# Hybrid decoder layer on eight cores: one load of the token rows, masks made on GpSimd, eight late weight slots, stores in long rows

## What was changed

- The token rows are loaded once, by feature tile, after chunks 4 to 7, into a room of their own, and serve for the squares (eight half sums after chunks 10 and 12, added on VectorE) and for the attention sum. The high parts of x move into the "early" room, the keys into the room of `mix`.
- The two mask loads go. A table of about 80 KB comes, and GpSimd makes the masks from it by adding and comparing token positions, after the low-rank product; the factor 1/16 moves into the exponentials. GpSimd also clears the attention rows.
- The eight banks of the key block are emptied by both engines, the two of head 3 first.
- Gate, log and decay tasks stand one to five chunks later in the lists.
- Eight more slots for weights after the last v block: five that rotate and three single-use ones; both slots of the "early" room come together.
- The rows of z are stored from `z`, 2 KB a row, as soon as z is there; y in two stores of 64 rows by 1024 columns and one of the 4 sampled rows, the last issued by ScalarE. Eight constants share one semaphore.

The core of the diff:

```diff
+ONCE2, SPARE2 = 3, 5
+LATE = RAW + SPARE + ONCE + MORE + LAST
...
-    comes += [("ms", f"e{HEADS - 1}", FIRST["cc"]), ("ms", f"ax{KT - 1}", AX_FIRST + KT - 1)]
+    comes += [("ms", f"e{HEADS - 1}", FIRST["cc"]), ("ms", f"e{HEADS - 1}", FIRST["cc"])]
     comes += [("used", last_chunk("cv") + 1, last_chunk("cv") + 1 + j) for j in range(LAST)]
+    comes += [("used", last_chunk("v1") + 1, last_chunk("v1") + 1 + j // 4) for j in range(ONCE2 + SPARE2)]
...
-            for j, done, n in ((0, "y_scaled_a", 1), (2, "y_scaled_v", 1), (1, "y_scaled_a", 2), (3, "y_scaled_v", 2)):
-                sp.wait_ge(s[done], n)
-                sp.dma_start(t["y"][:, j * W:(j + 1) * W], y_out[:, j * W:(j + 1) * W]).then_inc(y_stored, 16)
+            for done, cols in (("y_scaled_v", slice(2 * W, D)), ("y_scaled_a", slice(0, 2 * W))):
+                sp.wait_ge(s[done], 2)
+                sp.dma_start(t["y"][0:C, cols], y_out[0:C, cols]).then_inc(y_stored, 16)
...
-            g.wait_ge(s["lo_ready"], 2)
+            g.wait_ge(s["lo_ready"], 6)
...
-            for i in range(NT):
-                g.wait_ge(s["lo_ready"], 2 * i + 4)
-                g.dma_start(sq_in[i], t["x_tok"][i]).then_inc(load[f"sq{i}"], 16)
+            g.dma_start(tab[:], t["tab"]).then_inc(load["tab"], 16)
+            for i, n in enumerate((10, 12, 14, 16)):
+                g.wait_ge(s["lo_ready"], n)
+                k0, k1 = X_PARTS[i]
+                g.dma_start(x_tok[:, k0:k1], t["x_tiles"][:, k0:k1]).then_inc(load[f"xtok{i}"], 16)
...
-            g.wait_ge(s["ss_tok"], NT)
-            g.dma_start(mfac[:], t["m_fac"]).then_inc(load["mfac"], 16)
-            g.dma_start(ufac[:], t["u_fac"]).then_inc(load["ufac"], 16)
-
-            g.wait_ge(s["own_hi"], 2)
-            g.wait_ge(s["alr_mm"], 1)
-            for i, (k0, k1) in enumerate(X_PARTS):
-                g.dma_start(x_tok[:, k0:k1], t["x_tiles"][:, k0:k1]).then_inc(load[f"xtok{i}"], 16)
+            g.wait_ge(load["tab"], 16)
+            g.wait_ge(s["alr_mm"], 1)
+            g.wait_ge(s["own_hi"], 2)
+            iota = tab[:, 0:C].unsqueeze(1).to_broadcast([P, NCORES, C])
+            at = C
+            for n, fac in enumerate((ufac, mfac)):
+                start = tab[:, at:at + NCORES].unsqueeze(2).to_broadcast([P, NCORES, C])
+                col = cols_at[:, n, :]
+                g.tensor_tensor(col.rearrange("p (g j) -> p g j", g=NCORES), iota, start, ALU.add).then_inc(s["masks_made"], 1)
+                g.wait_ge(s["masks_made"], (NT + 1) * n + 1)
+                for i in range(NT):
+                    pos = tab[:, at + NCORES + i:at + NCORES + i + 1]
+                    g.tensor_scalar(fac[:, i, :], col, pos, None, ALU.is_lt).then_inc(s["masks_made"], 1)
+                at += NCORES + NT
+            g.wait_ge(s["masks_made"], 2 * NT + 2)
+            g.tensor_copy(mfac[C:P, NT - 1, TP - C:TP], tab[C:P, at:at + C]).then_inc(s["masks_made"], 1)
+            g.wait_ge(s["masks_made"], 2 * NT + 3)
+            g.wait_ge(s["std_own"], 1)
+            g.memset(atk[:, :, 0:256], 0.0).then_inc(s["at_zero"], 1)
...
-            g.wait_ge(s["zp_done"], 1)
-            g.dma_start(t["conv_p"], zp[:, :, C:C + 2]).then_inc(stored, 16)
-            g.dma_start(t["conv_s"], zp[:, :, TO:TO + 2]).then_inc(stored, 16)
+            g.wait_ge(s["ms_done"], ms_n(f"ax{KT - 1}"))
+            g.dma_start(s0, t["s0"]).then_inc(load["s0"], 16)
+            g.wait_ge(s["z_done"], 1)
+            g.dma_start(t["conv_p"], z[C - 2:C, :]).then_inc(conv_stored, 16)
+            g.dma_start(t["conv_s"], z[TW - 2:TW, :]).then_inc(conv_stored, 16)
...
-                FIRST["cv"] + 2: [lambda: low_rank_gate(2), lambda: low_rank_gate(3)],
-                FIRST["cv"] + 3: [lambda: low_rank_gate(4)],
-                FIRST["q"] + 4: [short_decays],
+                FIRST["cv"] + 6: [lambda: low_rank_gate(2), lambda: low_rank_gate(3)],
+                FIRST["cv"] + 7: [lambda: low_rank_gate(4)],
+                FIRST["q"] + 5: [short_decays],
...
-                for h in range(2):
-                    for a in range(2):
-                        nc.scalar.copy(kT[:, h, a * HALF:(a + 1) * HALF], banks[2 * h + a][:, 0:HALF])\
-                            .then_inc(acc_free[2 * h + a], 1)
+                for h, a, free in ((3, 1, ms_free[1]), (0, 0, acc_free[0]), (0, 1, acc_free[1]), (2, 0, tp_free[0])):
+                    nc.scalar.copy(kT[:, h, a * HALF:(a + 1) * HALF], banks[2 * h + a][:, 0:HALF]).then_inc(free, 1)
...
+            def token_squares(i, half):
+
+                for part in ((0, 3), (1, 2))[half]:
+                    act.wait_ge(load[f"xtok{part}"], 16)
+                if half or i:
+                    act.wait_ge(s["ss_tok"], NT * half + i)
+                k0 = half * KT // 2
+                run(squares[:], x_tok[:, k0:k0 + KT // 2, i, :], ACT.Square, accum_out=SS_HALF[:, i, half:half + 1])\
+                    .then_inc(s["ss_tok"], 1)
...
-            at(3, low_rank_weights)
+            at(6, low_rank_weights)
+            at(8, own_copy)
+            at(10, k_out)
             for i in range(NT):
-                at(i + 4, token_squares, i)
-            at(8, own_copy)
-            at(9, own_squares)
-            at(9, token_std, 4, slice(0, 4))
-            at(10, k_out)
+                at(10, token_squares, i, 0)
+                at(12, token_squares, i, 1)
+            at(12, own_squares)
+            at(13, token_std, 4, slice(0, 4))
...
+                for h, a, free in ((3, 0, ms_free[0]), (1, 0, acc_free[2]), (1, 1, acc_free[3]), (2, 1, tp_free[1])):
+                    v.tensor_copy(kT[:, h, a * HALF:(a + 1) * HALF], banks[2 * h + a][:, 0:HALF]).then_inc(free, 1)
...
+                    dve.wait_ge(s["masks_made"], 2 * NT + 2)
...
-            for i, c in enumerate((4, 4, 5, 5, 6)):
+            for i, c in enumerate((6, 6, 7, 7, 8)):
                 at(FIRST["cv"] + c, gate_pre, i)
```

More of the change, by code:

```diff
@@ L149, in build @@
         load = {n: ctx.enter_context(nc.semaphore("load_" + n)) for n in LOADS}
-        raw_in = [ctx.enter_context(nc.semaphore(f"raw_in{i}")) for i in range(RAW + SPARE + ONCE + MORE + LAST)]
+        raw_in = [ctx.enter_context(nc.semaphore(f"raw_in{i}")) for i in range(LATE + ONCE2 + SPARE2)]
         stored = ctx.enter_context(nc.semaphore("stored"))
+        conv_stored = ctx.enter_context(nc.semaphore("conv_stored"))
         y_stored = ctx.enter_context(nc.semaphore("y_stored"))
@@ L166, in build @@
         spare = over(ONCE * CK * W, "raw_spare", [P, SPARE, CK * W], F32)
-        x_hi = sb("x_hi", [P, KT, TX], F32R)
+        x_tok = sb("x_rows", [P, KT, NT, P])
+        late = over(0, "raw_late", [P, ONCE2 + SPARE2, CK * W], F32)
         hid_l = over(0, "hid_l", [P, FT, TW])
@@ L205, in build @@
         prod = sb("prod", [P, 4, TW])
+        squares = over(0, "squares", [P, KT // 2, P], F32)
         q_tok = sb("q_tok", [TO, 512])
@@ L211, in build @@
         ccb = sb("ccb", [TO, 512])
+        cols_at = E[:, E_LOGA:E_LOGA + 2 * TP].rearrange("p (n t) -> p n t", n=2)
+        tab = over(0, "tab", [P, C + 2 * NCORES + 2 * NT + C], F32)
         z = sb("z", [TO, 512])
@@ L274, in raw_slot @@
             places += [partner_room[:, i, :] for i in range(LAST)]
+            places += [late[:, i, :] for i in range(ONCE2 + SPARE2)]
             holder = [a for a, b in PAIRS if slot in (a, b)][0] if r - XCH >= PAIRED else slot
@@ L786, in final_decay @@
                 bank, free, _ = ms("f")
-                run(ex[0:C, 0, :], bank[0:C, :], ACT.Exp).then_inc(s["ex_f"], 1)
+                run(ex[0:C, 0, :], bank[0:C, :], ACT.Exp, scale=1.0 / TAU).then_inc(s["ex_f"], 1)
                 act.wait_ge(s["ex_f"], 1)
@@ L1124, in k_out, with tok_sum @@
                 dve.wait_ge(s["chunk_used"], XCH)
-                for h in (3, 2):
-                    for a in range(2):
-                        free = (tp_free if h == 2 else ms_free)[a]
-                        v.tensor_copy(kT[:, h, a * HALF:(a + 1) * HALF], banks[2 * h + a][:, 0:HALF]).then_inc(free, 1)
+                for h, a, free in ((3, 0, ms_free[0]), (1, 0, acc_free[2]), (1, 1, acc_free[3]), (2, 1, tp_free[1])):
+                    v.tensor_copy(kT[:, h, a * HALF:(a + 1) * HALF], banks[2 * h + a][:, 0:HALF]).then_inc(free, 1)
+            def tok_sum():
+                dve.wait_ge(s["ss_tok"], 2 * NT)
+                v.tensor_tensor(SS_TOK.unsqueeze(2), SS_HALF[:, :, 0:1], SS_HALF[:, :, 1:2], ALU.add).then_inc(s["sum_tok"], 1)
             def tok_rstd(n, cols):
@@ L1221, in attention @@
                 dve.wait_ge(s["ms_done"], ms_n(f"at{j}"))
-                dve.wait_ge(load["masks"], 16)
+                dve.wait_ge(load["consts"], 16 * 8)
                 dve.wait_ge(s["at_zero"], 1)
@@ L1541 @@
         maps.append({n + "_in": np.ascontiguousarray(y) for n, y in {
-            "x_t": xt, "x_own": own, "x_tok": xp[order].reshape(NT, P, D),
+            "x_t": xt, "x_own": own,
```

157 lines of the change are left out of this document (82 added, 75 removed).

## What the kernel has to compute

```python
xn = rmsnorm(x, g1); q, k, v, r, a_lr, cb, cc, ch, cu, cv = split(xn @ w_in)
loga = log_sigmoid(a_lr @ w_a2 + b_a) / 16              # decay of each key feature
S_t = diag(exp(loga_t)) S_{t-1} + k_t^T v_t;  o_t = q_t S_t   # gated linear attention, 4 heads
o_gla = rms(o) * gla_g * silu(r)
z = cc * ch;  o_conv = cb * conv3(conv_buf, z)          # short convolution; its last 2 rows are outputs
o_cm = gelu(cu) * (mix_within_128(layernorm(gelu(cv))) + b)
h = x + concat[o_gla, o_conv, o_cm] @ w_out
y = rmsnorm(h + (silu(hn @ w_gate) * (hn @ w_up)) @ w_down)   # hn = rmsnorm(h, g2)
```

## Where the time went without the edit

| | us |
|---|---|
| median of 3 runs | 733.34 (731.79 to 733.54) |
| the profiled execution, its own time | 738.87 |
| its span, on core 6, the slowest | 736.9 |
| spans of the eight cores | 730.2 to 736.9 |
| mean granted TensorE clock | 0.985 to 0.992 of full speed |
| busy: PE, DVE, ACT, POOL | 673.9, 551.7, 496.4, 17.6 |
| bytes moved by DMA | 220.89 MB, mean 300 GB/s |

### Profiler output for the unedited kernel

The page is one execution under the profiler, slowest core; times in us unless marked ns, Lnnn a source line. Parts: engine busy times, 40 slices in busy tenths (PEclk is TensorE's granted clock), DMA queues, the critical chain, the costliest instruction groups (busy, mean ns, idle before and its releaser), DMA issues.

```text
span 736.9 us, 8950 instructions; the slowest of 8 cores (730.2 to 736.9 us)
## 1 busy us (share of the span) xinstructions
PE 673.9 (91%) x3290; PEld 428.2 (58%) x3290; DVE 551.7 (75%) x609; ACT 496.4 (67%) x605; POOL 17.6 (2%) x35
## 2 busy tenths in 40 slices
PE   4985999999999999989998999999999999999993
PEld 4984666688798455556554555555555555455452
DVE  5335277997797699879877887877788787777873
ACT  4456397877757878787666666666666666666663
POOL 1300100000010000000000000000000000000000
PEclk9997999999999999999999999999999999999998
DMA  8999598998798999999999999999999999999980
GB/s 256 323 248 296 169 312 272 327 268 282 252 219 105 333 307 303 340 335 342 338 336 332 332 342 337 341 335 336 338 338 340 331 336 336 332 335 338 337 281 32
DMA packets 40619, 220.89 MB, mean 300 GB/s; under 512 B 4963, under 2 KB 4964, under 8 KB 22390
## 3 DMA queue, kind: packets, MB, share of 16 engines
q1 hardware_dynamic: 37728, 206.14, 86.5%
q0 software_dynamic: 2704, 14.16, 6.6%
q10 hardware_dynamic: 144, 0.02, 0.0%
HBM read 219.15 MB, written 1.16 MB: 299 GB/s over the span
## 4 chain that ended last, share of the span: by engine, by line
DMA 50%; PE 22%; DVE 18%; ACT 6%; issue 2%; SPq 0%; ACTq 0%; DVEq 0%
DVE w_lo L1459 15%; DMA raw_spare<-w_down_in 12%; DMA early<-w_gu_in 12%; DMA raw_spare<-w_gu_in 8%; DMA raw<-w_gu_in 8%; DMA raw<-w_in_in 6%; PE bank L402 6%; PE bank L404 5%; PE bank L403 5%; ACT w_hi L1030 4%; DMA raw<-w_down_in 2%; DMA raw<-x_t_in 1%; PE bank L453 1%; PE bank L454 1%; PE bank L410 1%
## 5 line engine op out<-in xcount | busy, mean ns | idle before, releaser
L1459 DVE TENSOR_TENSOR w_lo<-raw,w_hi 128x1024 fp32r<-128x1024 f32 x153 | 183.2, 1222 | 74.8 <-ACT w_hi L1030 71.8
L1030 ACT CAST w_hi<-raw 128x1024 fp32r<-128x1024 f32 x153 | 155.9, 1046 | 79.3 <-DMA raw<-w_gu_in 26.4
L1459 DVE TENSOR_TENSOR w_lo<-raw_spare,w_hi 128x1024 fp32r<-128x1024 f32 x112 | 133.3, 1221 | 38.3 <-ACT w_hi L1030 36.7
L402 PE MATMUL bank<-w_hi,hn 128*68 128x512 f32 x352 | 142.3, 404 | 16.9 <-DVE w_lo L1459 13.8
L1030 ACT CAST w_hi<-raw_spare 128x1024 fp32r<-128x1024 f32 x112 | 113.5, 1048 | 55.3 <-DMA raw_spare<-w_gu_in 31.9
L403 PE MATMUL bank<-w_hi,hn 128*68 128x512 f32 x352 | 139.2, 396 | 0.0
L404 PE MATMUL bank<-w_lo,hn 128*68 128x512 f32 x352 | 138.9, 395 | 0.0
L402 PEld LDWEIGHTS bank<-w_hi,hn 128*68 128x68 f32 x352 | 48.7, 138 | 73.0 <-DVE w_lo L1459 33.7
L1459 DVE TENSOR_TENSOR w_lo<-raw_partner,w_hi 128x1024 fp32r<-128x1024 f32 x61 | 73.1, 1222 | 23.7 <-ACT w_hi L1030 22.2
L1030 ACT CAST w_hi<-raw_partner 128x1024 fp32r<-128x1024 f32 x61 | 62.1, 1046 | 28.1 <-DMA raw_partner<-w_gu_in 13.3
L402 PE MATMUL bank<-w_hi,hid_h 128*68 128x512 f32 x176 | 70.8, 402 | 9.2 <-DVE w_lo L1459 8.4
(11 more groups left out here) (235 smaller groups left out, 911.1 us busy)
## 6 DMA issues: line engine op xcount, KB each, us to landing
raw_spare<-w_gu_in SPq DMA_DIRECT2D x30, 1024.0 KB, 15.0
raw<-w_gu_in SPq DMA_DIRECT2D x29, 1024.0 KB, 15.1
raw<-w_in_in SPq DMA_DIRECT2D x53, 512.0 KB, 8.1
early<-w_gu_in SPq DMA_DIRECT2D x15, 1024.0 KB, 15.2
raw<-w_down_in SPq DMA_DIRECT2D x15, 1024.0 KB, 15.3
raw_partner<-w_gu_in SPq DMA_DIRECT2D x14, 1024.0 KB, 15.1
raw_spare<-w_down_in SPq DMA_DIRECT2D x14, 1024.0 KB, 15.3
raw_partner<-w_down_in SPq DMA_DIRECT2D x8, 1024.0 KB, 15.3
```

What stands on the lines that cost most here:

```text
L402: pe.matmul(out, op_h, mv_h, start=first, stop=False)
L1030: nc.scalar.copy(w_hi[:, c % RING, :, :].rearrange("p k f -> p (k f)"), w[:, 0:CK * W])\
L1459: v.tensor_tensor(w_lo[:, c % RING, :, :].rearrange("p k f -> p (k f)"), w[:, 0:CK * W], f32(w_hi[:, c % RING, :, :].rearrange("p k f -> p ...
```

## On the chip

Faster: a run takes 1.4% less time than it did.

The changed kernel takes 721.87 us (median of 4 runs, 721.18 to 723.78), the kernel before beside it 732.57 us: ratio 0.9862, interval 0.9845 to 0.9879, so 10.1 us faster (8.9 to 11.4). The forecast was 716 us, 17.5 us faster; 721.87 lies inside its range of 703 to 727. Some executions take longer because the cores of a die are granted a lower clock; the ratios leave these out, the medians do not. The profiled execution after took 722.34 us, close to its median; that of before stood 5.5 us above its own, so the two traces must not be subtracted as they stand.

What follows compares the result with a forecast made beforehand. DMA bytes were taken to bound the kernel from 300 us, slots mostly holding the stream before 240 us. Early part 5.5, stores and slots 9, tail 3: 17.5 us off 733.3 gives 716 us, range 703 to 727.

Steps and rivals of the forecast that it cites:

- The bound: Whole kernel: DMA bytes set the end from 300 us; before 240 us slots mostly hold the stream, so faster engines mean earlier loads.
- Key block and bank copies: Early part: earlier key block 5.5 us, shorter TensorE stop 7.3, full clock 2 us; together 14.8 us that could be won.
- What eats it: Key block to log gates: ScalarE's 38.4 us list plus some 4 us of waits leaves 5.5 us of gain.
- head start: Early part: up to 14.8 us won around the key block, of which 5.5 us was taken as reaching the end.
- Masks: GpSimd after the low-rank product: ten passes making masks take 12.3 us, hidden under 17 us, costing nothing.
- The rival of slow masks: Before the first gate sum: masks over 17 us hold VectorE; at 5 us a pass, 750 us total; chance 0.07.
- Stores and late slots: Conv stores in long rows plus eight more slots, around 212 to 240 us: 9 us gained, 4 us the lower end.
- the hole: At 212 to 240 us: DMA at 131 GB/s; removing it lands the output projection's first load 8.8 us earlier.
- Tail: After the last DMA issue: y in 64 rows of 4 KB shared by all 16 engines saves 3 us (1 to 4).
- The second rival: Early part: the head start is lost, by late token rows or by ScalarE; 721 us, chance 0.15.
- signs of "right": Trace marks: short TensorE idle, 2.4 GHz, over 250 GB/s at 212 to 240 us, quick stores, 330 GB/s after 260 us.
- One of "wrong": Trace marks against the forecast: VectorE idle on GpSimd, ScalarE awaiting token rows, remaining hole, TensorE ending the chain after 300 us.

Runs made afterwards that it cites:

- e3: Changed kernel with half the token squares moved to after chunk 9 and the mask positions in their own room, first gate sum not waiting for masks: 715.69 us, ratio 0.9826.
- e4: Changed kernel with each of GpSimd's eight mask comparisons done twice: 733.13 us, ratio 1.0066 to the kernel before.
- e10: e3 plus own-row squares in two halves through the token squares' room, and gate, log and decay tasks moved earlier: 710.91 us, ratio 0.9760.
- e2: Changed kernel with GpSimd's compared positions in a room of their own and no wait for masks before the first gate sum: 719.08 us, ratio 0.9873.
- e8: Kernel before the change, with only the conv stores taken from z in rows of 2 KB: 729.18 us, ratio 0.9987.
- e5: Changed kernel with the old conv stores in 8-byte pieces put back: 721.55 us, ratio 0.9885 to the kernel before.
- e6: Changed kernel without its eight late slots, 14 rotating to the end: 725.15 us, ratio 0.9946 to the kernel before.
- e1: Changed kernel with the second half of the token squares moved forward to after chunk 9: 718.38 us, ratio 0.9861 to the kernel before.
- e9: Changed kernel with the old conv stores and without the late slots: 724.46 us, ratio 0.9944 to the kernel before.
- e7: Changed kernel with y put back into four stores of 68 rows by 512 columns: 721.26 us, ratio 0.9898 to the kernel before.

## Review

### Why the prediction was right and where it was wrong

**The bound** (right). The rows after 300 us, and e3, e4 and e10, show that a shift of the early part arrives at the end almost one for one, in both directions: 0.95 us for each us in e4, and from e2 to e10, on two chips, 7.2 us at block ch went with 8.2 us by the ratios.

**Key block and bank copies** (right in kind, 4 to 5 us too large). TensorE stops for 0.77 us, the clock stays at 2.4 GHz there, and the low-rank product ends 9.7 us earlier than before on one chip (76.6 in e8, 66.9 in e5), where 14.8 were forecast. Most of the difference is the key block itself, for which 5.5 us were taken: on the mean of the cores it ends 1.7 us earlier in e5 than in e8 (58.4 and 60.1) and 2.9 us earlier in the trace of after than in that of before (58.9 and 61.8). The marks of the forecast were those of core 6, the slowest, whose key block ended at 62.3.

**What eats it** (the step that failed). I took 5.5 us of the head start; at block ch 0.9 us is left (130.4 in e8, 129.5 in e5 and e6), 1.7 between the traces of before and after. That ScalarE's list was the eater I had right, and its end wrong: 99.5 to 101 us expected, 104.0 measured. The work on the list was sized well (38.4 us forecast, 37.6 between 59.1 and 104.0 less the waits). But the list began 2 us later, as the key block ended at 59.0, not 57, and ScalarE's waits came to 7.3 us, not 4: 1.5 for the low-rank product, 1.5 for a place in the ring of high parts, 3.7 and 0.6 for the gate sums. The mark that it was held against was late as well: 106.9 is core 6's, the mean of the cores was 104.9. And e1 shows that a list as short as I had assumed would not have helped, as the masks held the gate sum at the same place.

**Masks** (mis-sized, and their cover with them). Forecast 12.3 us under a cover of 17, "costs nothing"; measured 16.2 us under a cover of 16.0 (67.7 to 83.7), and the gate sum waits 0.28 us for them. The comparison took 1.56 us in a clean pass and up to 2.83, where I had 0.69 plus an issue of 0.54. Sized singly the step still looks harmless; its cost shows only when the other leg is shortened (e1, e3). The rival of slow masks was priced rightly: 13 us of lateness at the gate sum cost 14 us (e4).

The Trainium skill ("GPSIMD Engine Reference", section 4.1) puts GpSimd at about half of VectorE's speed for two-input elementwise work and near line rate for one input. This trace has it the other way round: 1.04 us for the two-input addition, 1.5 times the 0.69 us of VectorE's two-input pass, and 1.56 us for the comparison, with one tile and one value per partition as input, all over 512 columns. The Trainium skill ("GPSIMD Engine Reference", section 8) says that GpSimd shares its SBUF interfaces with VectorE and contends with its instructions that have two SBUF inputs. This trace agrees in part: the last pass, beside two weight splits in a row, took 2.83 us, but two passes that ran beside one split for 0.9 us took 1.55 and 1.56.

**Stores and late slots** (sum mis-sized, shares reversed). I took 9 us: 8.8 for the hole, and 0 to 3 for the slots, which were to keep it. Measured from e9 to the changed kernel: 6.0 us. Of that the slots bring 6.1 with the new stores in place, and the stores 1.7 with the slots in place, nothing without. The step "it lands 8.8 us earlier" seems right in the two traces (246.8 to 238.3, 8.5), but that nearness is in part luck: 1.7 us of it are the early part, and the trace of before is of an execution 5.5 us above its median. With all else as changed and on one chip the conv stores move that landing by 2.2 us (e5 239.7, e7 237.5). The landing times of the stores came as forecast; the step from the hole to the end did not. I had asked whether the stream would run dry after the hole, and answered it with the slots as a help; the trace of e8 shows that it does run dry, at once, and that this is the larger effect.

**Tail** (right): 3 us forecast, 3.3 us by the traces, 2.6 by the ratio.

**The sum.** 1 + 6 + 3 = 10 us, the measured 10.1. The range held, but the mechanism did not: of the two largest terms one was nearly lost and the other smaller and made by the slots. The second rival's time, 721 us, is what came, and its reason as well: the head start was lost; it had 0.15. That it came so near is partly luck, as it kept the 9 us of the middle whole and started from 733.3, where the kernel before now has 732.57. Of the signs named ahead, VectorE's wait on GpSimd showed as 0.28 us. Two of the signs of "right" missed: 223 GB/s at 212 to 240 us where I wanted over 250, as the slots are full there, and 324 at 260 to 300 where I wanted 330. One of "wrong" showed: TensorE ends the chain for a while beyond 300 us, since the loads are still 6.6 us ahead of ScalarE at chunk 120 (near 300 us) and the lead is used up only by 371 us (means of the cores).

### What to carry to other kernels

A head start is worth what the next queue lets through: before crediting it, write down for the first instruction that needs two things when each is ready, and price the later leg after the first is shortened; a wait of 0.3 us hid a second bound here that was just as late. A hole in the DMA stream cost here only what the slots behind it could have taken: multiply the free slots by their size first, and if they are full soon after, more slots come before better stores. And read a hole from more than one execution before pricing it, above all when the one traced is longer than the median. An edit that makes an engine start earlier is best followed by moving its tasks up the list until the new bound shows, as e10 did.

### What the runs showed of the hardware that I had not expected

- On GpSimd a comparison of 128x512 against one value per partition takes 1.56 us, the addition of two broadcast operands 1.04 us, and a clearing of 128x1024 0.95 us.
- A store of 4 KB in 8-byte pieces delays more than itself: the rate at 212 to 240 us is 164 GB/s in e5 with two of them and 223 in the changed kernel. Right behind them an 8 KB store took 20.3 us to land; issued after the rows of 2 KB had landed, 4.0 us.
- TensorE's clock followed the waits: 2.4 GHz where the changes had removed a stop, and 1.2 GHz at 100 to 107 us, where a new one had come (17 matmuls in 7.1 us). It hardly mattered there: on the one core whose clock stayed up, block ch came 0.4 us sooner after the low-rank product than on the next best.
